# A transformer pair on one core: 26 of a layer's 64 down panels as 2x2 block products in seven products

### What does this kernel compute?

```python
for l in range(DEPTH_2):                      # 2 layers
    ...                                       # attention, retention, w_o
    h = rmsnorm_2(x, mlp_norm[l])
    x = x + jnp.square(jax.nn.relu(h @ w_up[l])) @ w_down[l]    # (256 x 8192) @ (8192 x 2048)
return rmsnorm_2(x, final_norm)
```

### What does the change do?

In each half of the two layers' down products, 13 of the 32 panels (every second one from the third to the 27th) form the 2x2 by 2x2 block product from seven block products rather than eight. The four sums of weight tiles (128x512 each) and the four sums of row tiles (128x128 each) are made by GpSimd, in place in `raw` for one of the weight sums. ScalarE and VectorE split the three further weight tiles (`thi`, `tlo`, 1536 columns) and the row sums (`xshi`, `xslo`, 512 columns). The seven products use all eight PSUM banks; near the end of a half VectorE adds the extra banks' combinations to x. The order in which GpSimd fetches the last gains moves, and some semaphores are merged. The diff's core:

```diff
+SEVENS = 13
+
+
+def is_seven(i, u):
+
+    return u == 2 if i == 0 else i < 7 and u % 2 == 0
+
+
+def seven(half, i, u):
+
+    return SEVENS * half + 2 * i - 1 + u // 2
...
+        tsum = [under_top[:, :], under_low[:, 1536:3072]]
+        xsum = under_low[:, 0:512]
+        xshi, xslo = flat_xT[:, 512:1024], flat_xT[:, 1024:1536]
+        thi, tlo = flat_xT[:, 4096:5632], flat_xT[:, 5632:7168]
+        usum = [under_top[:, 512 * i:512 * i + 512] for i in range(3)]
+
+        def tsum_of(half, u):
+
+            return tsum[(SEVENS * half - 1 + u // 2) % 2]
...
+                def seven_products(half, Q, i, u, k0, begin=False, end=False):
+
+                    c0 = first_bank if half == 0 else 4 - first_bank
+                    s0, m = 4 - c0, seven(half, i, u)
+                    high, low = {}, {}
+                    for j in range(4):
+                        high[j], low[j] = [w[:, u % 2, 512 * j:512 * j + 512] for w in (whi, wlo)]
+                    for j in range(3):
+                        high[4 + j], low[4 + j] = [w[:, 512 * j:512 * j + 512] for w in (thi, tlo)]
+
+                    def tile(kk, r):
+                        return [stage[:, (2 * u + kk) % 4, part * SEQ + r * P:part * SEQ + (r + 1) * P] for part in range(2)]
+
+                    def summed(j):
+                        return [x_[:, j * P:(j + 1) * P] for x_ in (xshi, xslo)]
+
+                    def one(bank, x_, w, start=False, stop=False):
+                        return mm(psum(bank), x_, w, start=start, stop=stop)
+
+                    plain = ((s0, tile(0, 0), 0), (c0, tile(1, 0), 2))
+                    turned = ((c0 + 2, tile(1, 1), 6),)
+                    mixed_ = ((c0 + 1, summed(3), 3), (s0 + 1, summed(0), 1), (s0 + 2, summed(1), 5), (s0 + 3, summed(2), 4))
+                    pe.wait_ge(sig["hi"], 4 * Q + u + 1)
+                    pe.wait_ge(sig["sth"], k0 + 2 * u + 2)
+                    if begin:
+                        if half == 0:
+
+                            pe.wait_ge(sig["upd"], up_at["upd"] + 64)
+                        else:
+                            pe.wait_ge(sig["resid"], add["resid"] + 2)
+                    for bank, x_, w in plain:
+                        one(bank, x_[0], high[w], start=begin and bank >= s0 and bank < s0 + 4)
+                    pe.wait_ge(sig["stl"], k0 + 2 * u + 2)
+                    for bank, x_, w in plain:
+                        one(bank, x_[1], high[w])
+                    pe.wait_ge(sig["hit"], at["hit"] + m + 1)
+                    for bank, x_, w in turned:
+                        one(bank, x_[0], high[w])
+                        one(bank, x_[1], high[w])
+                    pe.wait_ge(sig["xshi"], at["xshi"] + m + 1)
+                    for bank, x_, w in mixed_:
+                        one(bank, x_[0], high[w], start=begin and bank >= s0 and bank < s0 + 4)
+                    pe.wait_ge(sig["xslo"], at["xslo"] + m + 1)
+                    for bank, x_, w in mixed_:
+                        one(bank, x_[1], high[w])
+                    need_panel(Q, u)
+                    for bank, x_, w in plain + mixed_[0:2]:
+                        one(bank, x_[0], low[w], stop=end and bank >= s0 and bank < s0 + 4)
+                    pe.wait_ge(sig["lot"], at["lot"] + m + 1)
+                    for bank, x_, w in turned + mixed_[2:4]:
+                        last = one(bank, x_[0], low[w], stop=end and bank >= s0 and bank < s0 + 4)
+                    last.then_inc(sig["pan"], 1)
...
-                    for u in range(4):
-                        panel(half, Qh, u, k0, begin=u == 0)
-                    with pe.Fori(1, 7) as i:
+
+                    def quad(i, begin=False, end=False):
                         for u in range(4):
-                            panel(half, Qh + i, u, k0 + 8 * i)
+                            if add and (u == 2 if begin else u % 2 == 0):
+                                seven_products(half, Qh + i, i, u, k0 + 8 * i, begin=begin, end=end and u == 2)
+                            else:
+                                panel(half, Qh + i, u, k0 + 8 * i, begin=begin and u == 0)
+
+                    quad(0, begin=True)
+                    with pe.Fori(1, 6) as i:
+                        quad(i)
+                    quad(6, end=True)
...
@@ ScalarE, down @@
+                def panel(half, i, u, fast=False):
 
                     Q, k0 = at["quad"] + 8 * half + i, 8 * i + 2 * u
                     act.wait_ge(sig["pan"], 4 * Q + u - 1)
                     for kk in range(2):
                         act.copy(stage[:, (2 * u + kk) % 4, 0:SEQ], hT[:, bass.ds(k0 + kk, 1), :].rearrange("p o n -> p (o n)"))\
                             .then_inc(sig["sth"], 1)
+                    if fast:
+                        m = seven(half, i, u)
+                        act.wait_ge(sig["xsum"], at["xsum"] + m + 1)
+                        act.copy(xshi, xsum).then_inc(sig["xshi"], 1)
+
+                        act.wait_ge(sig["tsum"], at["tsum"] + m + 1)
                     split(Q, u, D, used=False)
+                    if fast:
+                        act.copy(thi, tsum_of(half, u)).then_inc(sig["hit"], 1)
+
+                def first_sum(half):
+                    c0 = first_bank if half == 0 else 4 - first_bank
+                    act.wait_ge(sig["pan"], 4 * (at["quad"] + 8 * half + 6) + 3)
+                    act.copy(usum[0], psum(4 - c0)).then_inc(sig["u1"], 1)
...
@@ VectorE, down @@
+                def panel(half, i, u, fast=False):
 
                     Q, k0 = at["quad"] + 8 * half + i, 8 * i + 2 * u
                     for kk in range(2):
...
                         dve.wait_ge(sig["sth"], at["sth"] + 64 * half + k0 + kk + 1)
                         tt(stage[:, k, SEQ:2 * SEQ], hT[:, bass.ds(k0 + kk, 1), :].rearrange("p o n -> p (o n)"),
                            stage[:, k, 0:SEQ].bitcast(F32), SUB).then_inc(sig["stl"], 1)
+                    if fast:
+                        m = seven(half, i, u)
+                        dve.wait_ge(sig["xshi"], at["xshi"] + m + 1)
+                        tt(xslo, xsum, xshi.bitcast(F32), SUB).then_inc(sig["xslo"], 1)
                     split(Q, u, D)
+                    if fast:
+                        dve.wait_ge(sig["hit"], at["hit"] + m + 1)
+                        tt(tlo, tsum_of(half, u), thi.bitcast(F32), SUB).then_inc(sig["lot"], 1)
+
+                def sums(half):
+
+                    s0 = 4 - (first_bank if half == 0 else 4 - first_bank)
+                    c = [slice(half * 1024 + n * 512, half * 1024 + n * 512 + 512) for n in range(2)]
+
+                    def added(r, n, u):
+                        return stt(x[:, r, c[n]], u, scale(r), x[:, r, c[n]], MUL, ADD) if scale else tt(x[:, r, c[n]], x[:, r, c[n]], u, ADD)
+
+                    u1, u2, u3 = usum
+                    dve.wait_ge(sig["u1"], at["u1"] + half + 1)
+                    tt(u2, psum(s0 + 2), u1, ADD)
+                    added(0, 0, u1)
+                    dve.drain()
+                    tt(u3, psum(s0 + 3), u2, ADD)
+                    tt(u1, psum(s0 + 1), u2, ADD)
+                    dve.drain()
+                    added(1, 0, u3)
+                    added(0, 1, u1)
+                    tt(u2, psum(s0 + 1), u3, ADD)
+                    dve.drain()
+                    added(1, 1, u2).then_inc(sig["uall"], 1)
...
@@ GpSimd, once a layer @@
+                def sevens(up_at, at):
+
+                    def weights(half, i, u):
+                        Q = at["quad"] + 8 * half + i
+                        b11, b12, b21, b22 = [raw[:, u, 512 * j:512 * j + 512] for j in range(4)]
+                        t3, t2, t4 = [tsum_of(half, u)[:, 512 * j:512 * j + 512] for j in range(3)]
+                        pool.wait_ge(sig[f"raw{u}"], 16 * (Q + 1))
+                        tt(t3, b22, b12, SUB)
+                        tt(b12, b12, b11, SUB)
+                        pool.drain()
+                        tt(t2, b22, b12, SUB)
+                        pool.drain()
+                        tt(t4, b21, t2, SUB).then_inc(sig["tsum"], 1)
+
+                    def rows(i, u):
+                        k = 8 * i + 2 * u
+                        a1, a2 = [hT[:, bass.ds(k + kk, 1), :].rearrange("p o n -> p (o n)") for kk in range(2)]
+                        s1, s2, s3, s4 = [xsum[:, P * j:P * j + P] for j in range(4)]
+                        tt(s1, a1[:, P:SEQ], a2[:, P:SEQ], ADD)
+                        tt(s3, a1[:, 0:P], a1[:, P:SEQ], SUB)
+                        pool.drain()
+                        tt(s2, s1, a1[:, 0:P], SUB)
+                        pool.drain()
+                        tt(s4, a2[:, 0:P], s2, SUB).then_inc(sig["xsum"], 1)
+
+                    for half in range(2):
+                        if half:
+
+                            pool.wait_ge(sig["uall"], at["uall"] + 1)
+                            pool.wait_ge(sig["xslo"], at["xslo"] + SEVENS)
```

(127 more changed lines are left out.)

18 lines of the change are left out of this document (9 added, 9 removed).

### What does the profiler show before the change?

How to read it: one execution, slowest core, us unless ns; L and a number is a source line. 1 busy time by engine, 2 the same in 40 slices (tenths; PEclk the granted TensorE clock), 3 DMA queues, 4 the chain that set the end, 5 groups by cost and what they waited for, 6 DMA issues and landing times.

```text
span 3284.4 us, 45113 instructions
## 1 busy us (share of the span) xinstructions
PE 3258.7 (99%) x17342; PEld 2811.9 (86%) x17342; DVE 1972.3 (60%) x2229; ACT 1502.1 (46%) x1755; POOL 267.7 (8%) x211
## 2 busy tenths in 40 slices
PE   8999999999999999999999999999999999999999
PEld 8999888888888888888888888888888888888887
DVE  7898665555555656565555555565656555555555
ACT  5345454434454544544443444454444444444444
POOL 6422000000000034000000000001500000000000
PEclk9999999999999999999999999999999999999999
DMA  7544565655555555455656566655545565556664
GB/s 210 164 132 156 190 205 185 191 187 191 192 193 193 171 182 168 141 189 180 192 183 192 188 192 193 193 178 172 188 145 180 192 192 187 185 190 192 193 192 152
DMA packets 249319, 598.54 MB, mean 182 GB/s; under 512 B 22296, under 2 KB 64248, under 8 KB 248184
## 3 DMA queue, kind: packets, MB, share of 16 engines
q1 hardware_dynamic: 248056, 591.17, 56.6%
q0 software_dynamic: 768, 5.24, 0.4%
q10 hardware_dynamic: 384, 0.58, 0.0%
HBM read 594.86 MB, written 2.10 MB: 182 GB/s over the span
## 4 chain that ended last, share of the span: by engine, by line
PE 96%; DVE 3%; ACT 1%; DVEq 0%; DMA 0%; issue 0%; SPq 0%; ACTq 0%
PE ps L1079 31%; PE ps L653 21%; PE ps L1325 18%; PE ps L659 11%; PE ps L1040 3%; PE ps L727 2%; PE ps L735 2%; PE ps L728 2%; PE ps L1382 1%; PE ps L596 1%; PE ps L1377 1%; DVE wlo L2180 1%; PE ps L1219 0%; PE ps L1217 0%; PE ps L837 0%; DMA x<-in_x 0%
## 5 line engine op out<-in xcount | busy, mean ns | idle before, releaser
L2180 DVE TENSOR_TENSOR wlo<-raw,whi 128x2048 fp32r<-128x2048 f32 (+1 forms) x425 | 971.1, 2285 | 667.6 <-ACT whi L1494 667.1
L1494 ACT CAST whi<-raw 128x2048 fp32r<-128x2048 f32 x425 | 805.2, 1895 | 495.0 <-PE ps L659 426.4
L653 PE MATMUL ps<-xT,whi 128*128 128x512 f32 x3072 | 733.6, 391 | 1.4 <-DVE xT L2198 1.1
L1079 PE MATMUL ps<-whi,stage 128*128 128x512 f32 x3040 | 725.9, 389 | 0.0
L1079 PEld LDWEIGHTS ps<-whi,stage 128*128 128x128 f32 x3040 | 570.4, 188 | 118.1
L653 PEld LDWEIGHTS ps<-xT,whi 128*128 128x128 f32 x3072 | 564.6, 188 | 111.6 <-issue 1.3
L1325 PE MATMUL ps<-whi,xT 128*128 128x512 f32 (+1 forms) x1792 | 444.2, 389 | 1.1 <-DVE wlo L2807 0.9
L659 PEld LDWEIGHTS ps<-xT,wlo 128*128 128x128 f32 x3072 | 393.9, 191 | 14.9
L659 PE MATMUL ps<-xT,wlo 128*128 128x256 f32 x3072 | 398.5, 283 | 0.0
L1887 ACT CAST stage<-big 128x256 fp32r (+1 forms) x384 | 136.9, 404 | 546.6 <-PE ps L1079 535.6
L1079 PE MATMUL ps<-wlo,stage 128*128 128x512 f32 x1520 | 381.1, 389 | 0.0
(11 more groups left out here) (460 smaller groups left out, 2337.6 us busy)
## 6 DMA issues: line engine op xcount, KB each, us to landing
raw<-in_mlp_w SPq DMA_DIRECT2D x128, 1024.0 KB, 5.1
raw<-in_w_up SPq DMA_DIRECT2D x128, 1024.0 KB, 5.3
raw<-in_w_down SPq DMA_DIRECT2D x128, 1024.0 KB, 5.5
raw<-in_w_in SPq DMA_DIRECT2D x100, 1024.0 KB, 5.1
raw<-in_w_o SPq DMA_DIRECT2D x32, 1024.0 KB, 5.6
raw<-in_w_out SPq DMA_DIRECT2D x16, 1024.0 KB, 5.0
raw<-in_w_in SPq DMA_DIRECT2D x16, 832.0 KB, 4.5
raw<-in_w_uq SPq DMA_DIRECT2D x8, 768.0 KB, 4.5
```

What stands on the lines that cost most here:

```text
L653: mm(psum(bank + j), whi[:, u % 2, c:c + P], xT[:, k, :], start=k == 0, stop=False)
L1079: return mm(psum(bank + 2 * r + n), x_of(kk, part, r), w[:, u % 2, c:c + 512], start=begin and kk == part == 0 and w is whi, stop=stop)
L1494: act.copy(whi[:, u % 2, 0:width], raw[:, u, 0:width]).then_inc(sig["hi"], 1)
L2180: tt(wlo[:, u % 2, 0:width], raw[:, u, 0:width], whi[:, u % 2, 0:width].bitcast(F32), SUB).then_inc(sig["lo"], 1)
```

### How long did it take before?

| | |
|---|---|
| time, median of 3 runs | 3285.27 us (3284.72 to 3285.77) |
| span of the profiled execution | 3284.4 us |
| PE busy | 3258.7 us, 99% of the span |
| DVE busy | 1972.3 us, 60% |
| ACT busy | 1502.1 us, 46% |
| POOL busy | 267.7 us, 8% |
| granted TensorE clock | 0.999 of full speed |
| chain that ended last: PE | 96%, of it 31% on L1079 (the matmuls of the down panels) |

### What happened to the run time?

Slower: a run takes 4.2% more time than it did.

The changed kernel takes 3423.38 us (median of 4 runs, 3421.70 to 3424.11) against 3284.99 before (median of 4): 138.4 us more, ratio 1.0421 with a 95% interval of 1.0406 to 1.0435.

A forecast was written before the change was run, and what follows sets the result against it. VectorE and GpSimd taking turns were the bound: 8.2 us plus four large sums, 5.0, and four small, about 0.4 each, make 14.8, perhaps 14.4, a pair against 10.87; 52 times 3.6 is 187 us slower: 3472 us, range 3400 to 3550.

The forecast's parts named there:

- TensorE sets the pace, a pair of panels in 45 matmuls takes 10.19 us and saves 35 us: Down products: TensorE is the bound; a pair takes 10.19 us instead of 10.87, saving 35 us over 52 pairs.
- VectorE's added splits alone would fit: Down-product panels: VectorE's large and small subtractions and sums' low parts, 8.7 us a pair by length, alone would fit.
- VectorE and GpSimd exclude each other when both read two tiles from memory: Down-product pairs: the two engines' two-tile operations run one after the other, 14.8 us a pair, perhaps 14.4.
- VectorE's share of the pair: Down-product pair: VectorE's 8.2 us, lengths less the overlap of neighbours, adds in full to GpSimd's sums.
- The strongest way to the other side: Exclusion holds only for attention's tiles; GpSimd's 7 us fit, TensorE stays bound, near 3251 us; faster by over 0.2%: 8%.

### Why was the prediction right in direction and 49 us too high?

**The step "TensorE sets the pace, a pair of panels in 45 matmuls takes 10.19 us and saves 35 us" was right as far as it went.** With GpSimd's sums left out, and all else of the change in place, the kernel took 3251.1 us, 33.9 less than before, and a pair took 10.20 us.

**The step "VectorE's added splits alone would fit" was right** by the same run: 33.9 of the 35 us were saved although VectorE and ScalarE did all their further subtractions and casts, and VectorE was busy for 8.3 of a pair's 10.2 us.

**The step "VectorE and GpSimd exclude each other when both read two tiles from memory" was right, and is the main cause of the loss.** In the changed kernel GpSimd's eight sums of a pair of panels take 13.6 us, though they need 7.6 undisturbed, and TensorE waits; a pair went from 10.87 to 13.6 us, which in 48 intervals is 131 of the 138.4 us. With fills of the same length in place of the sums, which read nothing, the kernel took 3265.6 us; with the sums whole and VectorE's two-tile subtractions replaced by one-tile reductions of the same length, it took 3265.6 us too. Both are faster than before, so neither GpSimd's length nor the order of the waits explains the loss: it takes a reading GpSimd operation and a two-tile VectorE operation at the same time. The prediction spoke of GpSimd sums that read two tiles; the runs had no sum with one input, and whether one would do was not tested. The trace of the kernel before has only a hint: a 256-wide GpSimd multiplication of one tile took 0.85 us where VectorE read one tile from SBUF, and 1.07 to 1.13 us the three times that VectorE's two-tile operations ran beside it.

**The term that was mis-sized is VectorE's share of the pair.** The prediction added VectorE's 8.2 us to GpSimd's 6.6 and came to 14.8, then, with 0.4 allowed for overlap, 14.4. Measured is 7.6 for GpSimd undisturbed (the small sums and the pauses between dependent sums had been counted 1.0 us too low) and 13.6 in all, so VectorE delays it by 6.0 us, not by 8.2 or the 7.8 left after the allowance. That the forecast came as near as it did is in part luck, since the two errors have opposite signs: with GpSimd's measured 7.6 the full addition gives 15.8. Where the other 2.2 us of VectorE's time go was not tested; perhaps the start and end of an operation can pass beside the other engine's. The difference of 0.8 us a pair, times 48, is 38 us of the 49. The other 11 are four intervals too many (52 pairs were counted, but a half's 13 seven-product panels have 12 intervals; 4 times 3.5 us is 14) and 4 us of rounding, less the starts and ends of the halves, which the prediction left out and which cost 7 us; among them is TensorE's wait of 4.1 us for the first sums of the first layer.

**The strongest way to the other side, that the exclusion was peculiar to another stage's tiles, did not occur.** The exclusion appeared here with nearly the same size: a 512-wide sum was drawn out from 1.28 to 3.17 us, after 3.34 in attention.

A side forecast, made behind the result, failed. With one panel in four in seven products, VectorE's and GpSimd's work for four panels adds up to 18.8 us of TensorE's 21.06, and a gain of 14 us was expected; the kernel took 3303.0 us, 18 more than before. Room in sum is not enough: the trace shows a loop through the weights' slot, a load of 5.5 us, sums drawn out to 11.8 and splits of 4.8, 22.1 us in all, which is longer than the 21.06 us in which TensorE does four panels. That this loop is the cause is read from the trace and was not tested by itself.

### What carries over to other kernels?

Saving matmuls pays only if what makes their operands can run beside what is already there: ask for every operation moved to GpSimd not only whether GpSimd has time, but whether VectorE at that time reads two tiles from SBUF, and add the two times where it does; here 7.6 and 8.2 us add up to 15.8, and a pair took 13.6. Look in the old trace for a place where both already ran; here one GpSimd sum of 3.34 us instead of 1.29 foretold the loss. Then check the longest loop through a buffer, from its release over the load, the sums and the splits, against the time the matmuls leave for it.

### What did the runs show of the hardware?

- A GpSimd fill of 1408 fp32 columns (1.28 us) ran inside a 2048-wide two-input subtraction of VectorE with no delay to either; a two-input GpSimd sum of 512 columns beside the same subtraction took 3.17 us instead of 1.28.
- A one-input reduction on VectorE over 2048 columns took 2.29 us, as long as the two-input subtraction, and did not delay GpSimd's sums (1.30 us each). Nor did VectorE copies of 512 columns from PSUM to SBUF, which write a whole tile (1.29 us for the sum beside them).
- TensorE had been busy throughout, then waited 4.1 us; half a microsecond after it went on, its granted clock fell to the lower of its two levels for 3.4 us, with a matmul every 0.43 us, before they were back at 0.226. Over the 6.7 us from its restart the granted clock was 0.75.
